# Hybrid decoder layer on eight cores: where the fifth row's norm, the result rows and the short pass of the 31 taps stand, and how long LayerNorm's banks are held

## The chip, the cores and the metric

The program runs on all 8 cores of one Trainium2 chip. Each core takes one prompt sequence (2048 rows of 1024) and one eighth of the sample group (16 sequences of 8 steps, one tile of 128 rows). The cores exchange nothing. The metric is device time in microseconds of the slowest core. Engines are named as in the profile: PE (TensorE), PEld (its weight loads), DVE (VectorE), ACT (ScalarE), POOL (GpSimd), SP (SyncE, which here only starts DMAs).

## The reference

One layer for both groups, all weights shared:

```
u = rmsnorm(x) @ w_in                      # [conf_val | conf_gate | q k v | z | beta | a]
c = swish(layernorm(causal_conv31(conf_val * sigmoid(conf_gate))))      # 512 channels
q, k, v = silu(causal_conv4(qkv)); q, k L2-normed; beta, decay from b, a
o = chunked gated delta rule over 4 heads of 128 (chunks solved by powers of a triangular matrix)
x = x + concat(c, rmsnorm(o) * silu(z)) @ w_out
x = x + (silu(gate) * val) @ w_down,  [gate|val] = causal_conv3(rmsnorm(x) @ w_up)   # 2 x 2816
x = x + (p @ w_ple) * sigmoid(x @ w_ple_gate)
y = rmsnorm(x)
```

The convolution's histories and the delta rule's final states are returned as well.

## The kernel before, in words

Rows are worked in tiles of 128 (called rows or tiles, `t`) and in four blocks: `BLOCKS = [(3, 1), (4, 0), (4, 0), (5, 0)]`, prompt tiles and sample tiles. Block 3 has a fifth tile, which does not fit in the 512 columns of a PSUM bank, so each of its projections runs over two ranges, 512 and 128 columns (`rngs`).

One list of units, `schedule()`, is written out by hand, and each of the five engine programs walks the same list and issues its own share of each unit, so a unit's place in the list is its place in every engine's queue. For block b the list has: `projections(b)` (glu, q k v, z, the convolutions, LayerNorm), then the delta rule's steps of block b (`delta_steps`) interleaved with dense work. That dense work is the feed-forward part of the block before (`ffn_units(b - 1, extra)`: 11 groups of `up` and `fconv`, 24 `down` units for four tiles, then `pt`, `normf`, `normb`, the gate `ple` in two halves h = 0 and 1, and the result `finsq`, `finrstd`, `fin`), with `extra` = `norm_units(b + 1)`, the load (`xa`), square sum (`nsq`, ACT), inverse root (`nrstd`, POOL), scaling (`nscale`, DVE) and transposition (`normb`, PE, then DVE) of the next block's input tiles, spread among the `down` units. Then `wout` of block b, and the next block. So block 1's gate stands in the loop of block 2, together with the norms of block 3's five tiles; the load of the fifth tile (`xa`, SP) goes into the buffer of the third and waits for its `nscale`.

The PSUM banks are handed out by `Banks.take` in the order of PE's list: a counter walks a ring and skips banks that are held. Ring "all" is the banks 0 to 7 and serves the projections and `wout` (and everything of block 0), ring "dense" is 0 to 4 and serves feed-forward and gate, ring "delta" is 5 to 7. PE waits before its first matmul into a bank until the bank's last readers are done. `held` keeps a bank out of the walk: the four banks of a 31-tap pass from its first to its last tap, `qn` (the norms of q and k), `gc`, and LayerNorm's two, `lnm` and `lnq`. LayerNorm of a range is seven pieces (`ln`, piece 0 to 6); PE's piece is 2, ACT reads `lnm` in piece 3 (lines 1156 and 1157), DVE reads `lnq` in piece 3 (line 1442), and piece 4 is the next unit of it.

The 31 taps (`cconv`, line 753) are 32x32 matmuls, 496 for a pass, in four groups of 8 taps (`g`), the last of 7. Block 3 has two passes: 512 columns, its four groups behind the first four q k v columns, and 128 columns, all four groups behind column 6. Columns 8 to 11 are v.

Line 962 is `up`, 1001 `down`, 1027 and 1032 the gate's two products, 664 the projections q k v z, 949 `wout`, 638 the transposes of `normb`, 1064 `nsq`, 1264 the gate's sigmoid on ACT, 1271 `finsq`, 1629 and 1631 DVE's product and addition behind the gate (1629 empties the bank `pe`), 1648 the result row on DVE, 1576 DVE's addition that empties `wout`'s banks, 1652 POOL's inverse roots, 1668 the weight groups' loads (three buffers `wr`; one 1 MB load for each group of 512 columns), issued from POOL's queue.

Of the kernel before, what the change touches and what calls it, by code (L numbers as in the profile page):

```python
# [10 lines left out]
ALU = mybir.AluOpType  # L11
# [19 lines left out]
LASTB = len(BLOCKS) - 1  # L31
# [45 lines left out]
def projections(b):  # L77
# [5 lines left out]
    if b and passes(b) > 1:  # L83
        conv[6] = [("cconv", b, 1, g) for g in range(4)]
    for c in range(16 if b else 12):
# [100 lines left out]
def ffn_units(b, extra):  # L186
# [9 lines left out]
    out.append((4 * nt, [("fconv", b, 10)] + ([("upout", b, 10)] if ns or b == LASTP else [])))  # L196
    late = []
    for h in range(2):
        for g in range(3):
            for t in range(nt):  # L200
                late.append(((8, 8, 6)[g] * 4, [("down", b, h, g, t)]))
# [10 lines left out]
    for t in range(nt):  # L212
        if t + 1 < nt:
            out.append((8, [("normb", b, t + 1, "ple")]))
        if t + 2 < nt:
            out.append((0, [("normf", b, t + 2, "ple")]))
        out.append((40, [("ple", b, t, 0)]))
    out.append((40, [("ple", b, 0, 1)]))
# [121 lines left out]
def build_once(counts, banks):  # L340
# [206 lines left out]
    def yrow(t):  # L547

        return xa[t % 2]
# [60 lines left out]
    def pe_program(pe):  # L610
# [15 lines left out]
        for u in schedule():  # L626
# [102 lines left out]
            elif kind == "cconv":  # L729
# [17 lines left out]
                for j in range(g * 8, min(g * 8 + 8, CK)):  # L747
                    for turn in range(SIDE):
                        for i in range(SIDE):
# [4 lines left out]
                            if j == CK - 1 and turn == SIDE - 1 and p == (1 if ns else r):  # L754
                                ins.then_inc(*fills("cconv", b, i, r))
                                banks.held.discard(banks.of[("cconv", b, i, r)][0])
            elif kind == "ln" and u[2] == 3:
                for name in ("lnm", "lnq"):
# [514 lines left out]
    def dve_program(dve):  # L1273
# [6 lines left out]
        for u in schedule():  # L1280
# [342 lines left out]
            elif kind == "ple":  # L1623
# [7 lines left out]
                dve.tensor_tensor(out=xrow(t)[:, hs], in0=xrow(t)[:, hs], in1=s[:], op=ALU.add).then_inc(*sig("xple", b, t, h))  # L1631
            elif kind == "fin":
                t = u[2]
                sm = small[:, 25 + t * 4:29 + t * 4]
                dve.wait_ge(*done("frst", b, t))
                dve.wait_ge(*done("gfin", 0))
                dve.wait_ge(*done("xple", b, t, 1))
                if t >= 2:
                    dve.wait_ge(*done("y_out%d" % (t - 2), b))
                else:  # L1640
                    for tt in range(sum(BLOCKS[b - 1]) if b == LASTB else 0):
                        dve.wait_ge(*done("y_out%d" % tt, b - 1))
                    for tt in range(sum(BLOCKS[b + 2]) if b + 2 <= LASTB else 0):
                        dve.wait_ge(*done("hb", b + 2, tt, "mix"))
                    for q in range(4 if b < LASTB else 0):
                        dve.wait_ge(*done("usave", b, 10, q))
                    dve.wait_ge(*filled("fconv", b, 10, 3, last_range(b)))
                dve.scalar_tensor_tensor(out=yrow(t), in0=xrow(t), scalar=sm[:, 3:4], in1=gfin_bc[:], op0=ALU.mult, op1=ALU.mult).then_inc(*sig("y", b, t))

    def pool_program(pool):  # L1650
# [22 lines left out]
        for u in schedule():  # L1673
# [198 lines left out]
            elif kind == "finrstd":  # L1872
                t = u[2]
                pool.wait_ge(*done("fss", b, t))
                pool.tensor_scalar(out=small[:, 26 + t * 4:27 + t * 4], in0=small[:, 25 + t * 4:26 + t * 4], scalar1=1.0 / D, scalar2=EPS, op0=ALU.mult, op1=ALU.add).then_inc(*sig("fms", b, t))
                pool.wait_ge(*done("fms", b, t))
                pw(small[:, 28 + t * 4:29 + t * 4], small[:, 26 + t * 4:27 + t * 4], 1).then_inc(*sig("frst", b, t))

    def sp_program(sp):
        stores = []  # L1880
        for u in schedule():
# [47 lines left out]
            elif kind == "fin":  # L1929
                t = u[2]  # L1930
                dst = y_s if t >= npt else y_p[(first_tile(b) + t) * 128:(first_tile(b) + t + 1) * 128, :]
                sp.wait_ge(*done("y", b, t))
                sp.dma_start(out=dst, in_=yrow(t)).then_inc(*landed("y_out%d" % t, b))
# [101 lines left out]
```

## Time and profile before

| | |
|---|---|
| median of 3 runs | 1633.07 us (1541.35 to 1651.99) |
| profiled execution | 1537.98 us, of it the span of the slowest core 1536.9 us |
| spans of the cores | 1520.2 to 1536.9 us |
| busy: PE, DVE, ACT, POOL | 1227.6, 731.5, 557.9, 345.0 us |
| mean granted TensorE clock | 0.911 to 0.918 |
| DMA | 154.34 MB by the core's queues, mean 100 GB/s |

The profile is of one execution, on its slowest core, core 3; times are from the start of its span. The busy share of PE counts overlapped matmuls. A bracket in a timeline row is the time that the engine stood idle just before it, and what released it.

### The profile page before, as it was taken

Reading aid. Unit: us, or ns where it says so; the run is one execution under the profiler, and the core shown is the slowest. Engines: PE = TensorE matmul, PEld = TensorE weight load, DVE = VectorE, ACT = ScalarE, POOL = GpSimd, SP = SyncE. Lnnn points to the kernel's source line nnn. Section 1 sums busy time; section 2 is a strip of 40 time slices with the busy share of each in tenths; the row PEclk is TensorE's granted clock in tenths of the full one; section 3 lists DMA queues with packets and bytes.
Section 4 is the critical chain, followed back from the end, with each engine's and each line's share of the span. In section 5 each row is a group of like instructions: output and inputs, shape, how many; then the busy total and the mean of one; then the engine's idle time right before and its main releaser. Section 6 shows DMA issues by size and latency. Waiting matters only on the chain.

```text
span 1536.9 us, 41051 instructions; the slowest of 8 cores (1520.2 to 1536.9 us)
## 1 busy us (share of the span) xinstructions
PE 1227.6 (80%) x14740; PEld 701.0 (46%) x14740; DVE 731.5 (48%) x1309; ACT 557.9 (36%) x1080; POOL 345.0 (22%) x859
## 2 busy tenths in 40 slices
PE   3786554886989888968999869857888898799896
PEld 1444444443555543435555435534555543455442
DVE  3344556433556455244665635223666556333225
ACT  2443341236334323254544133336444333223104
POOL 4411144112333211113232102003233101212000
PEclk9999656898999999989999979879999999899998
DMA  7831015732645596534554966213444486455361
GB/s 146 163 71 36 3 42 176 166 61 52 116 89 97 108 182 167 98 68 73 103 91 97 169 140 143 52 30 63 84 84 85 92 145 185 78 98 102 70 123 69
DMA packets 31202, 154.34 MB, mean 100 GB/s; under 512 B 3872, under 2 KB 8992, under 8 KB 17184
## 3 DMA queue, kind: packets, MB, share of 16 engines
q0 software_dynamic: 18720, 113.94, 41.8%
q1 hardware_dynamic: 12288, 37.77, 7.1%
q8 instruction: 127, 2.08, 0.5%
q14 instruction: 67, 0.55, 0.1%
HBM read 250.81 MB, written 15.55 MB: 173 GB/s over the span
## 4 chain that ended last, share of the span: by engine, by line
PE 68%; issue 12%; DVE 8%; ACT 8%; DMA 3%; POOL 1%; DVEq 0%; ACTq 0%; SPq 0%; POOLq 0%
PE pb L962 20%; PE pb L1001 10%; PE pb L664 7%; PE pb L949 4%; PE pb L753 3%; PE pb L984 3%; PE pb L1027 2%; PE pb L649 2%; PE pb L653 2%; PE pb L830 2%; PE pb L777 2%; PE pb L849 1%; PE pb L638 1%; PE pb L782 1%; PE pb L835 1%
## 5 line engine op out<-in xcount | busy, mean ns | idle before, releaser
L962 PE MATMUL pb<-hTf,wr 128*128 128x512 bf16 x1408 | 334.5, 383 | 6.0 <-issue 2.3
L962 PEld LDWEIGHTS pb<-hTf,wr 128*128 128x128 bf16 x1408 | 130.8, 99 | 144.2 <-issue 16.9
L1001 PE MATMUL pb<-wr,uniA 128*128 128x512 bf16 x704 | 165.3, 387 | 12.4 <-DVE uniA L1615 7.4
L664 PE MATMUL pb<-hTa,wr 128*128 128x512 bf16 x512 | 140.2, 428 | 24.9 <-ACT sig L1157 16.2
L1001 PEld LDWEIGHTS pb<-wr,uniA 128*128 128x128 bf16 x704 | 67.6, 99 | 87.5 <-issue 17.9
L1668 POOL DMA_DIRECT2D wr<-w_up x44 | 25.8, 587 | 325.7 <-PE pb L962 215.2
L1200 ACT ACTIVATE PTm<-pb 128x512 bf16<-128x512 f32 x102 | 60.8, 596 | 100.6 <-PE pb L830 100.3
L664 PEld LDWEIGHTS pb<-hTa,wr 128*128 128x128 bf16 x512 | 52.3, 108 | 95.5 <-issue 58.0
L1615 DVE SCALAR_TENSOR_TENSOR uniA<-pb,consts_sb,sig 128x512 bf16<-128x512 f32 x88 | 62.0, 746 | 56.1 <-ACT sig L1252 56.1
L638 PE MATMUL pb<-ident_b,hb 128*128 128x128 bf16 x408 | 35.5, 238 | 63.1 <-DVE hb L1306 51.6
L1482 DVE CAST Pm<-pb 128x512 bf16<-128x512 f32 x85 | 58.3, 685 | 49.0 <-PE pb L835 49.0
L1487 DVE TENSOR_TENSOR Rm<-Rm,pb 128x512 bf16<-128x512 bf16 x102 | 69.2, 679 | 25.4 <-PE pb L849 25.3
L1252 ACT ACTIVATE sig<-pb,consts_sb 128x512 f32<-128x512 f32 (+1 forms) x110 | 63.7, 620 | 47.7 <-PE pb L984 40.4
L1243 ACT ACTIVATE uniC<-pb 128x512 bf16<-128x512 f32 (+1 forms) x66 | 37.1, 562 | 109.9 <-PE pb L962 109.8
L1027 PE MATMUL pb<-wr,hTf 128*128 128x512 bf16 x256 | 64.7, 399 | 3.3 <-ACT hTf L1069 3.3
L1793 POOL TENSOR_TENSOR kbe<-tmk,cf 128x512 bf16<-128x512 bf16 x17 | 17.6, 1037 | 219.3 <-ACT tmk L1188 219.3
L638 PEld LDWEIGHTS pb<-ident_b,hb 128*128 128x128 bf16 x408 | 28.7, 107 | 72.9 <-issue 69.2
L830 PE MATMUL pb<-PTm,Pm 128*128 128x128 bf16 x340 | 35.2, 229 | 29.2 <-DVE Pm L1482 23.2
L1592 DVE CAST uniC<-pb 128x512 bf16<-128x512 f32 (+1 forms) x66 | 42.3, 641 | 27.6 <-PE pb L962 25.4
L753 PE MATMUL pb<-cbp,dgc 32*32 32x512 bf16 (+2 forms) x2480 | 39.1, 354 | 19.7 <-issue 18.6
L849 PE MATMUL pb<-Rm,PTm 128*128 128x128 bf16 x408 | 43.1, 233 | 6.3 <-DVE Rm L1487 6.1
L1456 DVE TENSOR_TENSOR Em<-Em,cf 128x512 f32<-128x512 f32 x17 | 11.8, 692 | 76.1 <-ACT Em L1182 76.1
(356 smaller groups left out, 2302.8 us busy)
## 6 DMA issues: line engine op xcount, KB each, us to landing
wr<-w_up POOLq DMA_DIRECT2D x44, 1024.0 KB, 8.8
wr<-w_in POOLq DMA_DIRECT2D x24, 1024.0 KB, 9.3
wr<-w_down POOLq DMA_DIRECT2D x16, 1024.0 KB, 8.8
wr<-w_pg POOLq DMA_DIRECT2D x8, 1024.0 KB, 10.2
y_p<-uniC SPq DMA_DIRECT2D x16, 512.0 KB, 2.7
uniC<-x_p SPq DMA_DIRECT2D x13, 512.0 KB, 7.0
uniA<-x_p SPq DMA_DIRECT2D x13, 512.0 KB, 18.7
wr<-w_down POOLq DMA_DIRECT2D x8, 768.0 KB, 8.3
```

The lines of the kernel that those rows point to most:

```text
L638: ins = pe.transpose(ob[:, kc * 128:(kc + 1) * 128], hbs[t % 2][:, kc * 128:(kc + 1) * 128], ident_b[:])
L664: ins = pe.matmul(o[:, 0:c1 - c0], lhsT=w[:, kc, (c % 4) * 128:(c % 4 + 1) * 128], rhs=hta(c0, c1)[:, kc, :], start=kc == 0, stop=kc == 7)
L753: ins = pe.matmul(o, lhsT=dgc[quad(i), kin, j, :], rhs=x, start=j == 0, stop=j == CK - 1)
L830: ins = pe.matmul(o[:, tcols(h)], lhsT=P[:, h, :], rhs=PT[:, h, :], start=True, stop=True)
L949: ins = pe.matmul(o, lhsT=mix(t * 128, t * 128 + 128)[:, kc, :], rhs=half[:, kc, :], start=kc == 0, stop=kc == 7)
L962: ins = pe.matmul(o[:, 0:c1 - c0], lhsT=wbuf(("wu", b, i))[:, kc, q * 128:(q + 1) * 128], rhs=htf(c0, c1)[:, kc, :], start=kc == 0, stop=k ...
L1001: ins = pe.matmul(bank("down", b, h, t), lhsT=act_rows(t * 128, t * 128 + 128)[:, k0 + kk, :], rhs=wbuf(("wd", b, h, g))[:, kk, :], start= ...
L1027: ins = pe.matmul(o, lhsT=htf(t * 128, t * 128 + 128)[:, kc, :], rhs=wbuf(("wp", b, h))[:, kc, :], start=kc == 0, stop=kc == 7)
L1200: act.activation(out=hb4(PTm[lvl % 3][:]), in_=bank("lT", b, t, lvl), func=AF.Identity).then_inc(*drains("lT", b, t, lvl))
L1252: act.activation(out=sg[a][:, 0:c1 - c0], in_=bank("fconv", b, i, a, r)[:, 0:c1 - c0], func=AF.Silu, bias=fbT[:, 2 * i + a:2 * i + a + 1]) ...
L1487: dve.tensor_tensor(out=hb4(Rm[lvl % 2][:]), in0=hb4(Rm[(lvl - 1) % 2][:]), in1=bank("rup", b, t, lvl), op=ALU.add).then_inc(*drains("rup" ...
L1615: dve.scalar_tensor_tensor(out=act_rows(c0, c1)[:, 2 * i + a, :], in0=bank("fconv", b, i, 2 + a, r)[:, 0:c1 - c0], scalar=fbT[:, 22 + 2 * ...
```

## The change

1. The four units of the fifth tile's norm (`nsq`, `nrstd`, `nscale`, `normb` of tile 4 of block 3) leave the 24 `down` units of block 1 and stand each behind one unit of the gate's first half. The other norm units of block 3 are 15 and not 19, and are spread over the same 24 `down` units by the same formula.
2. The result row of blocks 0, 1 and 2 is made by POOL in two instructions (row times inverse root, then times the gain) and not by DVE in one. Block 3's stays on DVE, under a semaphore of its own.
3. PE's list gives back LayerNorm's two banks at piece 4 and not at piece 3, in all blocks.
4. The 128-column pass of block 3's taps stands behind columns 9, 10 and 11 (one group, one, two) and not behind column 6, and its four banks are held from the first of these to the last.

```diff
     if b and passes(b) > 1:
-        conv[6] = [("cconv", b, 1, g) for g in range(4)]
+        conv.update({9: [("cconv", b, 1, 0)], 10: [("cconv", b, 1, 1)], 11: [("cconv", b, 1, 2), ("cconv", b, 1, 3)]})
...
     late = []
+    fifth = extra[-4:] if b + 2 <= LASTB and sum(BLOCKS[b + 2]) % 2 else []
+    extra = extra[:len(extra) - len(fifth)]
...
-        out.append((40, [("ple", b, t, 0)]))
+        out.append((40, [("ple", b, t, 0)] + (fifth[t] if t < len(fifth) else [])))
...
-            elif kind == "ln" and u[2] == 3:
+            elif kind == "ln" and u[2] == 4:
                 for name in ("lnm", "lnq"):
                     banks.held.discard(banks.of[(name, b, u[3])][0])
...
-            elif kind == "fin":
+            elif kind == "fin" and b == LASTB:
...
+            elif kind == "fin" and b < LASTB:
+                t = u[2]
+                sm = small[:, 25 + t * 4:29 + t * 4]
+                pool.wait_ge(*done("frst", b, t))
+                pool.wait_ge(*done("gfin", 0))
+                pool.wait_ge(*done("xple", b, t, 1))
+                if t >= 2:
+                    pool.wait_ge(*done("y_out%d" % (t - 2), b))
+                else:
+                    for tt in range(sum(BLOCKS[b + 2]) if b + 2 <= LASTB else 0):
+                        pool.wait_ge(*done("hb", b + 2, tt, "mix"))
+                    for q in range(4):
+                        pool.wait_ge(*done("usave", b, 10, q))
+                    pool.wait_ge(*filled("fconv", b, 10, 3, last_range(b)))
+                pool.tensor_scalar(out=yrow(t), in0=xrow(t), scalar1=sm[:, 3:4], scalar2=None, op0=ALU.mult).then_inc(*sig("yx", b, t))
+                pool.wait_ge(*done("yx", b, t))
+                pool.tensor_tensor(out=yrow(t), in0=yrow(t), in1=gfin_bc[:], op=ALU.mult).then_inc(*sig("y", b, t))
...
-                sp.wait_ge(*done("y", b, t))
+                sp.wait_ge(*done("y_last" if b == LASTB else "y", b, t))
```

## Rows read from the trace of the kernel before

**Rows 1.** The page, part 4: shares of the chain that ended last
```profile
PE 68%; issue 12%; DVE 8%; ACT 8%; DMA 3%; POOL 1%; DVEq 0%; ACTq 0%; SPq 0%; POOLq 0%
```

**Rows 2.** Waits of PE, whole span: us in total, times, longest
```profile
PE pb L638 <- DVE hb L1306: 51.6, 13, 12.8
...
PE pb L664 <- ACT sig L1157: 16.2, 3, 6.2
...
PE pb L949 <- DVE sig L1629: 11.5, 3, 5.2
...
PE pb L777 <- ACT sig L1157: 2.8, 1, 2.8
```

**Rows 3.** The chain that ended last, in order of time: start, us, what
```profile
879.73 11.22 DMA uniC<-x_p
```

**Rows 4.** Timeline of PE, 855 to 945: start, us, work, [idle before]
```profile
894.49 1.01 PE L638 MATMUL pb<-ident_b,hb 128*128 128x128 bf16 x8 [12.82 <-DVE hb L1306]
...
900.18 3.23 PE L1027 MATMUL pb<-wr,hTf 128*128 128x512 bf16 x8 [0.67 <-ACT hTf L1069]
```

**Rows 5.** Timeline of ACT, 855 to 945
```profile
891.09 1.06 ACT L1064 ACTIVATE sqt<-uniC 128x1024 bf16<-128x1024 f32 x1 [15.72 <-DMA uniC<-x_p]
...
904.78 0.60 ACT L1264 ACTIVATE sig<-pb 128x512 f32<-128x512 f32 x1
```

**Rows 6.** Windows of core 3: ..., PEclk, DMA share, GB/s last
```profile
885.00:890.00 5.00, 0.00 (x0) 0.00 (x0) 0.00 (x0) 0.00 (x0) 0.00 (x0) 0.50 0.96 224
```

**Rows 7.** Timeline of PE, 938 to 1078, block 3's projections
```profile
998.82 2.21 PE L753 MATMUL pb<-cbp,dgc 32*32 32x128 bf16 x241
...
1003.68 1.27 PE L753 MATMUL pb<-cbp,dgc 32*32 32x128 bf16 x128 [2.66 <-issue]
...
1008.80 1.46 PE L753 MATMUL pb<-cbp,dgc 32*32 32x128 bf16 x127 [3.85 <-issue]
...
1012.38 3.44 PE L664 MATMUL pb<-hTa,wr 128*128 128x512 bf16 x8 [2.12 <-issue]
...
1029.88 3.23 PE L664 MATMUL pb<-hTa,wr 128*128 128x512 bf16 x8 [3.67 <-ACT sig L1157]
```

**Rows 8.** Timeline of PE in block 0, 126 to 168
```profile
160.50 0.48 PE L817 MATMUL pb<-ident_b,A_bf 128*128 128x128 bf16 x3 [2.23 <-issue]
```

**Rows 9.** Timeline of PE, 648 to 712, block 2's projections
```profile
693.68 0.46 PE L777 MATMUL pb<-gU,Ms_p 128*128 128x128 f32 x2 [3.38 <-ACT szT L1104]
```

**Rows 10.** Timeline of PE, 560 to 640, block 0's gate to block 1's wout
```profile
597.77 3.57 PE L949 MATMUL pb<-qkvT,mixT 128*128 128x512 bf16 x8 [5.18 <-DVE sig L1629]
...
612.20 1.89 PE L949 MATMUL pb<-wr,mixT 128*128 128x512 bf16 x8
...
622.53 1.89 PE L649 MATMUL pb<-hTa,wr 128*128 128x512 bf16 x8
```

**Rows 11.** Timeline of ACT, 560 to 640
```profile
595.21 1.06 ACT L1271 ACTIVATE sqt<-xt 128x1024 bf16<-128x1024 f32 x1 [1.73 <-DVE xt L1631]
```

**Rows 12.** Timeline of DVE, 560 to 640
```profile
593.57 0.69 DVE L1629 TENSOR_TENSOR sig<-sig,pb 128x512 f32<-128x512 f32 x1 [0.43 <-ACT sig L1264]
```

**Rows 13.** Timeline of POOL, 560 to 640
```profile
590.12 0.56 POOL L1652 TENSOR_TENSOR small<-small,mhalf 128x1 f32<-128x1 f32 x1
...
600.72 0.60 POOL L1668 DMA_DIRECT2D wr<-w_in  x1
```

**Rows 14.** DMA issues of 590 to 620: KB each, median us from issue to landing
```profile
wr<-w_in POOLq DMA_DIRECT2D x2, 1024.0 KB, 9.0
```

**Rows 15.** Groups of POOL: busy us, mean ns | idle before
```profile
L1818 POOL TENSOR_TENSOR xt<-kdec,Bsel 128x1024 bf16<-128x1024 bf16 x4 | 7.6, 1892 | 0.0
...
L1803 POOL MEMSET xt<- 128x2176 bf16 x1 | 1.9, 1931 | 0.0
```

**Rows 16.** Timeline of DVE, 477 to 482
```profile
478.67 1.50 DVE L1554 TENSOR_TENSOR on_bf<-o_sb,uniS 128x512 bf16<-128x512 f32 x1 [1.30 <-POOL uniS L1652]
```

**Rows 17.** Timeline of POOL, 477 to 482
```profile
478.48 1.14 POOL L1798 TENSOR_TENSOR Rm<-Rm,ident_b 128x512 bf16<-128x512 bf16 x1
```

More of the change, by code:

```diff
@@ L1640, in dve_program @@
                 else:
-                    for tt in range(sum(BLOCKS[b - 1]) if b == LASTB else 0):
+                    for tt in range(sum(BLOCKS[b - 1])):
                         dve.wait_ge(*done("y_out%d" % tt, b - 1))
[L1643 to L1646, printed above, removed]
                     dve.wait_ge(*filled("fconv", b, 10, 3, last_range(b)))
-                dve.scalar_tensor_tensor(out=yrow(t), in0=xrow(t), scalar=sm[:, 3:4], in1=gfin_bc[:], op0=ALU.mult, op1=ALU.mult).then_inc(*sig("y", b, t))
+                dve.scalar_tensor_tensor(out=yrow(t), in0=xrow(t), scalar=sm[:, 3:4], in1=gfin_bc[:], op0=ALU.mult, op1=ALU.mult).then_inc(*sig("y_last", b, t))
     def pool_program(pool):
```

## The prediction, made before the changed kernel ran

> **What bounds the kernel now.** I read first the chain that ended last: 68% of it is PE, another 12% PE's own issue, and DVE and ACT hold 8% each [rows 1]. So the end is set by PE and its gaps, and a change to another engine counts only where PE waits for it. Second, the list of PE's waits. Four of its entries touch the change: 51.6 us for `hb` in 13 waits, the longest 12.8; 16.2 us for ACT's line 1157 in three; 11.5 us for DVE's line 1629 in three, at the starts of `wout`; and 2.8 us at line 777 [rows 2]. Third, the timelines around these four, and the engine that each names.
>
> **Level.** My sum is made against the profiled execution, 1537.98 us with a span of 1536.9. The median shown is 1633.07, 95 above it; of the three runs one, 1541.35, is near the profile and two are far above. The terms below are time on PE, and hold at either level.
>
> **Part 1, the fifth row's norm.** The load of tile 4 goes into tile 2's buffer, leaves at 879.73 and takes 11.22 us [rows 3]. ACT idles 15.72 for it and squares at 891.09; PE waits 12.82, transposes at 894.49, and the gate's first product starts at 900.18 [rows 4, 5]. After the change nothing ahead of the gate waits for that load: PE goes on at about 881.7 (894.49 less 12.82), and the first product stands near 887.4. What is moved: one square sum (1.06 on ACT), one inverse root on POOL, one scaling on DVE and eight transposes on PE (1.01); all of it is still done, now behind the gate's first half. The square sum stands behind the first sigmoid, which was 4.6 behind the first product (904.78 against 900.18), so at about 892: 1 us after the load landed. What can eat the gain: the DMA engines are 0.96 busy at 885 to 890 [rows 6], and POOL, no longer held by tile 4's root, issues the 1 MB of `w_out` some 13 us earlier, into the same stretch, which may put the load back by 0 to 3 us, on ACT ahead of the second tile's sigmoid. The other 15 units are spread wider over the 24 `down` units, so that rows 2 and 3 are done a little later (0.3). Bounds 9 to 12.8; I take 11.5, near the wait itself.
>
> **Part 4, the short pass.** It starts at 998.82 and the next projection at 1012.38: 13.56 us, of which 8.63 is gaps of issue (2.66, 3.85, 2.12) and 4.9 work [rows 7]. The 496 matmuls remain, so about 5 us is paid again. The gaps may be gone when the pass is cut in three with columns between: the four groups of the long pass do so, and of block 0's three such places one has a gap of 2.23 [rows 8], the others about half; or they may come whole. 0 to 8.6, I take 3 (three places of about 1). The 3.67 us before 1029.88, for ACT's line 1157, goes, since LayerNorm of the first range is then not queued behind column 6's pass [rows 7]. It adds a wait: four banks held from column 9 on, where `lnm` and `lnq` of the second range or `qn` hold more, leave a ring of three, and a v column then waits for ACT to empty the one before; queued behind it are the following v and z columns, and behind ACT's four evictions the products of z. I count 2 us (two evictions), and 1 more where LayerNorm's second pair leaves the delta ring one bank. 13.56 + 3.67 − 5 − 3 − 2 − 1 = 6.2, which I take as 6.5, since most of the projections here run at the lower level of the clock (3.44 and 3.23 for eight matmuls that take 1.89 elsewhere, [rows 7, 10]), and shorter gaps give a little of that back. Bounds: 0, with all gaps back and a wait of 6; 12, with none.
>
> **Part 3, LayerNorm's banks.** In block 0 the 2.8 at line 777 [rows 2] is a bank given back to the ring at piece 3 while ACT still reads it; held one piece longer, it is skipped: 2.5 back, 0 to 2.8. In blocks 1 and 2 two waits for line 1157 of about 6.2 each (16.2 in rows 2 less block 3's 3.7) are of that kind, but there DVE reads the other bank in the same piece, so that the first of them stays partly, at most 2.5 each is to be had, and the taker of the skipped bank meets another: block 2's first delta product waits 3.38 for a z eviction already now [rows 9], and with the walk moved by two, z's banks fall on the delta ring's three. Between 0 and 5 for both, I take 0.5, nearest to the row that shows the collision.
>
> **The walk of the banks, moved by part 3.** Each block holds two banks one unit longer, and the counter skips them, so that what follows stands two banks further. Followed through the code, `wout` of block 1 begins on bank 0 and not 4, of block 2 on 0 and not 2, of block 3 on 2 and not 4. Bank 4 is the last gate tile's, which DVE's line 1629 empties last. This is the 5.18 wait at 597.77; from the gate's end, 592.59, to the last `wout` product at 612.20 there are 19.6 us, where eight products, seven steps of 1.73, need 12.1 [rows 10]: 7.5 to be had, part of it the lower clock after the wait (3.57). The two other waits of this entry are 6.3 together [rows 2], of which I count 5.6. Gross 13. Against it stands part 2.
>
> **Part 2, the result row on POOL.** For DVE it frees nothing that PE waits for: DVE idled 0.43 ahead of line 1629 [rows 12], since the cycle there is ACT's and DVE's, 3.37 a tile (sigmoid, product, addition, square sum after 1.73 idle, [rows 11]). So by itself it is worth 0. On POOL a product of 128x1024 took 1.89 in bf16 and a memset of 2176 took 1.93 [rows 15]; no fp32 product of that size is in the trace. I estimate 2.1 for the second instruction and 1.05 for the first, 3.2 together, plus 0.9 for the root (0.19 and 0.56 with their gap): 4.1 a tile against the cycle of 3.37. POOL falls behind by about 3 us in four tiles, and the last row must be done before the next weight load is issued: about 607 instead of 600.72 [rows 13]. Such a load lands after 9.0 [rows 14], at about 616; its weights are used at 622.53 [rows 10], less the 7.5 of the walk, 615. One late microsecond, three times. And DVE's addition with both inputs in SBUF may be held by POOL's instruction: at 478.67 an operation of 0.68 took 1.50 on DVE, while POOL worked at 478.48 for 1.14 [rows 16, 17]. That is 0.8, seen once, so I count 0.6 a tile for three tiles at the first boundary and nothing where ACT is later. 13 − 3 − 2 = 8. Bounds −6 (held wholly through both instructions) and 13.
>
> The Trainium skill ("GPSIMD Engine Reference", Key points) says that GpSimd shares its SBUF interfaces with VectorE and contends with VectorE's instructions that have two SBUF inputs; it speaks against part 2, and the 1.50 against 0.68 agrees with it; by it the result is rival 1. Its section on performance versus the Vector engine gives 4497 ns for an fp32 `tensor_tensor` of 2048; half of that is an estimate of 2.2 for the second instruction, by which the sum would lose 0.1 a row more.
>
> **Sum.** 11.5 + 6.5 + 2.5 + 0.5 + 8 = 29, so 1538 − 29 = 1509.
>
> **The rivals.** 1. *The port decides part 2.* DVE's line 1631 starts while POOL is inside a result row and is held to its end, so that POOL's 3.2 enters the cycle: 3.37 becomes about 6.2, 2.8 more for each of three tiles, 8.5 at a boundary, shared among the boundaries by what the new walk hides. The walk's 8 becomes −3: 1520. For it, rows 16 and 17; against it, that POOL's row stands only behind the square sum and root, where DVE is in its next product from PSUM. 2. *Only the first part pays.* Taps bring their gaps with them, the skipped banks meet the next ones: 1538 − 12 = 1526. For it, rows 8 and 9. 3. *All gross gains arrive*: 12.8 + 12 + 2.8 + 0.5 + 13 = 41, 1497. For it, that POOL idles at these places (2.5 between roots). 4. *Slower: POOL's queue.* The weight loads of the next projections stand behind four result rows. With a row of y us, the load leaves at 590.7 + 4(y + 0.9) and lands 9.0 later; from y above 5 it is later than the use at 622.53. At y = 9 it lands at 639.3, 16.8 late at each of three boundaries, 50 against the other parts' 21: 1567. It makes the kernel slower than before from y = 6.6, where it is 7 late three times, twice what rows 15 give, which only long holds by DVE could make. 5. *The change doesn't do what it says*: the walk lands on banks as late as before. That is within rival 2.
>
> **How the numbers follow.** The forecast has 0.5, with 1497 to 1526 as its own range (the terms' bounds taken together, not all at one end); rival 1 0.19, rival 2 0.11, rival 3 0.15, rival 4 0.05. On this alone the range would be 1497 to 1526. The three runs shown lie at two levels, and the time on record may be a median at the upper one, where 1633 less 3 to 29 is 1604 to 1630; I give that 0.3, too much to leave out, so the high end is 1630. A measurement of this kernel can tell about 2% from no change, 31 us here, 1507: of the forecast two fifths lie below, with rival 3 makes 0.35 faster, 0.60 within, 0.05 slower.
>
> **What would show it.** Part 1: no wait of PE for line 1306 at the gate above 2 us; the square sum of tile 4 within 2 us of the first sigmoid. Part 4: the time from column 6 to column 7 down by 13, and the gaps around columns 9 to 11 summed. Part 3: no wait at line 777 for 1157. Walk: `wout`'s first product within 1 us of the gate's end at three places. Part 2: POOL's two instructions' mean, the mean of line 1631 (0.69 now), the time of the weight load behind the last result. The prediction is wrong if the fp32 product on POOL takes over 4 us, if line 1631 grows beyond 1.5, or if a new wait of over 5 us appears at block 3's v columns.

## The result, and the profile after

The changed kernel is slower. Its time is 1.0113 of the time before, with a 95% interval of 1.0076 to 1.0151, which is 17 us. The median of its six executions is 1557.57 us, that of six executions before is 1542.3 (the 1633.07 ahead is the median of the first three of these, of which two were slow executions, as the 1601.67 of the changed kernel was, where cores 0 to 3 had a granted clock of 0.86 against 0.91 on the others; such executions are left out of every comparison below). I had forecast 1509. The change of 1.1% is below the 2% bound, but clear of zero and on the other side. The measured time lies in the range that I gave, but only because that reached up for the level of the executions, not for this cause; the range that the terms alone gave, 1497 to 1526, is missed.

The profile is of one execution of the changed kernel. I read core 3, as before. From line 197 on the code of PE, ACT and DVE is shifted by two lines (line 1027 is now 1029, 949 is 951, 1629 is 1631, 1576 is 1578), POOL's roots are at line 1650, its weight loads at 1666, and its two instructions for a result row at 1890 and 1892.

First a table which shows where the time went. A stretch lasts from the end of the last product named by one row to the end of the last product named by the next, read from PE's timeline on each core. Each number is the median of the eight cores, in us.

| stretch | before | change |
|---|---|---|
| block 1's q k v z (664), after its `glu` | 75.1 | 78.4 |
| block 1's gate (1027), after its `down` | 41.7 | 32.8 |
| `wout` of block 1 (949) | 21.8 | 14.2 |
| block 2's `glu` (649) | 13.8 | 28.1 |
| `wout` of block 2 | 16.7 | 14.2 |
| block 3's `glu` | 18.8 | 32.8 |
| block 3's q k v z | 103.6 | 98.4 |
| `wout` of block 3 | 25.3 | 34.5 |

The chain that ended last, by engine (the profile's page, of core 1, the slowest), shows the new member, POOL, with 4% where [rows 1] has 1%:

```profile
PE 64%; issue 12%; DVE 8%; ACT 7%; DMA 4%; POOL 4%; DVEq 0%; ACTq 0%; POOLq 0%; SPq 0%
```

Three stretches grew by 14.3, 14.0 and 9.2 us, 37.5 together. They are the three places where the gate of blocks 0, 1 and 2 is followed by the next block's `wout`, and so the three at which POOL makes result rows. The first two lie between a block's gate and the end of the next block's `glu`, the third in block 3's `wout`, behind block 2's gate. Everything else that moved by more than 2 us, but the first row, became shorter.

At the first of them POOL is the engine to look at (its timeline, start, us, work):

```profile
590.34 2.88 POOL L1890 TENSOR_SCALAR uniC<-xt,small 128x1024 f32<-128x1024 f32 x1 [0.84 <-POOL small L1650]
...
593.37 2.71 POOL L1892 TENSOR_TENSOR uniC<-uniC,gfin_bc 128x1024 f32<-128x1024 f32 x1
...
597.92 2.85 POOL L1890 TENSOR_SCALAR uniC<-xt,small 128x1024 f32<-128x1024 f32 x1 [0.85 <-DVE xt L1633]
...
611.30 2.85 POOL L1890 TENSOR_SCALAR uniC<-xt,small 128x1024 f32<-128x1024 f32 x1 [0.36 <-POOL small L1650]
...
614.30 2.35 POOL L1892 TENSOR_TENSOR uniC<-uniC,gfin_bc 128x1024 f32<-128x1024 f32 x1
...
616.59 0.63 POOL L1666 DMA_DIRECT2D wr<-w_in  x1
...
617.63 0.57 POOL L1650 TENSOR_TENSOR small<-small,mhalf 128x1 f32<-128x1 f32 x1
```

A result row takes 2.85 and 2.35 us in its two instructions, not the 3.2 together that I had estimated, and with its root the period is 6.7 us. The last row ends at 616.6. Only then the next weight load leaves (616.59; it was 600.72 in [rows 13]), and only then POOL makes the first root of the rows that `wout` has produced (617.63). What these roots are made from, ACT's square sums, was there before (ACT's timeline, first and third row):

```profile
599.60 0.19 ACT L1066 ACTIVATION_READ_ACCUMULATOR sqt<-xt 128x1 f32 x1
...
616.07 0.19 ACT L1066 ACTIVATION_READ_ACCUMULATOR sqt<-xt 128x1 f32 x1
```

So the first root stood for 17.8 us behind nothing but POOL's own queue.

DVE at the same place:

```profile
603.44 1.29 DVE L1578 TENSOR_TENSOR xt<-uniA,pb 128x512 f32<-128x512 f32 x2 [5.00 <-POOL uniC L1892]
...
610.12 1.28 DVE L1578 TENSOR_TENSOR xt<-uniA,pb 128x512 f32<-128x512 f32 x2 [5.40 <-POOL uniC L1892]
...
618.37 0.75 DVE L1308 TENSOR_SCALAR hb<-xt,small 128x1024 bf16<-128x1024 f32 x1 [6.96 <-POOL small L1650]
```

DVE's addition that empties `wout`'s banks (1578) writes into the row which POOL is still reading, and waits for it, 5.00 and 5.40 us. This is the wait on `y` of the block before. It stood in the old kernel too, where DVE itself had made the row and it cost nothing. At 618.37 the scaling waits for POOL's root.

PE, the engine that ends last:

```profile
591.25 1.89 PE L951 MATMUL pb<-qkvT,mixT 128*128 128x512 bf16 x8
...
603.33 1.89 PE L951 MATMUL pb<-wr,mixT 128*128 128x512 bf16 x8
...
610.96 3.57 PE L651 MATMUL pb<-hTa,wr 128*128 128x512 bf16 x8 [4.96 <-DVE xt L1578]
...
619.97 0.89 PE L640 MATMUL pb<-ident_b,hb 128*128 128x128 bf16 x8 [2.57 <-DVE xt L1578]
...
628.24 1.89 PE L651 MATMUL pb<-hTa,wr 128*128 128x512 bf16 x8 [2.08 <-DMA wr<-w_in]
```

The walk of the banks did what was forecast: `wout` starts without a wait, where 5.18 us stood in [rows 10], and its eighth product is at 603.33, 8.9 us earlier than before. Then PE waits 4.96 for a bank of DVE's addition, 2.57 for the next and 2.08 for the late weights. The eight products behind the first wait take 3.57 us instead of 1.89; the granted clock of 610.9 to 614.5 is 0.50. On seven of the eight cores there is such a wait for weights, of 1.4 to 4.1 us.

The two instructions in POOL's groups, and DVE's addition with both inputs in SBUF, in DVE's groups:

```profile
L1890 POOL TENSOR_SCALAR uniC<-xt,small 128x1024 f32<-128x1024 f32 x12 | 34.5, 2875 | 6.9 <-POOL small L1650 3.0 <-DVE xt L1633 2.4 <-PE pb L1034 1.5
...
L1892 POOL TENSOR_TENSOR uniC<-uniC,gfin_bc 128x1024 f32<-128x1024 f32 x12 | 29.2, 2435 | 1.8
```
```profile
L1633 DVE TENSOR_TENSOR xt<-xt,sig 128x512 f32<-128x512 f32 x32 | 22.2, 692 | 3.3
```

The addition has a mean of 692 ns, the same as before the change. It was not held to a degree that the mean shows.

The fifth row. PE and ACT at block 1's gate, and the load in the list of DMA issues (core 3, 880 to 905):

```profile
893.28 3.52 PE L1029 MATMUL pb<-wr,hTf 128*128 128x512 bf16 x8 [0.88 <-ACT hTf L1071]
...
903.72 3.42 PE L1029 MATMUL pb<-wr,hTf 128*128 128x512 bf16 x8 [2.00 <-ACT hTf L1071]
```
```profile
901.30 1.06 ACT L1066 ACTIVATE sqt<-uniC 128x1024 bf16<-128x1024 f32 x1 [2.53 <-DMA uniC<-x_p]
```
```profile
uniC<-x_p SPq DMA_DIRECT2D x1, 512.0 KB, 13.9
```

The gate's first product is at 893.28, 6.9 us earlier than in [rows 4], although the last `down` product ahead of it ends 6.8 us later than before (885.4 against 878.6), mostly from the loss at the first boundary: the 12.82 wait is gone. But the load took 13.9 us instead of 11.22, ACT waited 2.53 for it ahead of the second tile's sigmoid, and PE 2.00.

The short pass, PE's timeline of block 3's projections (answering to [rows 7]):

```profile
1024.66 1.28 PE L755 MATMUL pb<-cbp,dgc 32*32 32x128 bf16 x128 [1.71 <-DVE uniA L1358]
...
1028.82 1.22 PE L755 MATMUL pb<-cbp,dgc 32*32 32x128 bf16 x123 [0.43 <-issue]
...
1032.40 0.82 PE L666 MATMUL pb<-hTa,wr 128*128 128x512 bf16 x3 [1.18 <-issue]
...
1037.61 1.43 PE L755 MATMUL pb<-cbp,dgc 32*32 32x128 bf16 x124 [2.84 <-issue]
...
1043.66 0.18 PE L726 MATMUL pb<-ones_b,uniS 128*128 128x1 bf16 x1 [4.42 <-issue]
```

The gaps of issue are 0.43, 1.18, 2.84 and 4.42, 8.9 us; they were 8.63. They moved with the pass; the 4.42, behind its last group at line 726, stands on no core of the kernel before.

Of PE's waits on this core:

```profile
PE pb L640 <- DVE hb L1308: 49.8, 14, 11.2
...
PE pb L951 <- DVE sig L1631: 1.5, 1, 1.5
```

The entries for ACT's line 1157 (16.2 and 2.8 in [rows 2]) are gone altogether, and that for the product behind the gate is 1.5 instead of 11.5.

### The profile page after: what moved, and what is told of

It is laid out like the page before. It is cut to its first block, busy times and chain, and to the rows that moved or that the text cites. A ratio compares the mean times of both kernels' runs of the same rounds, so it can differ in the third digit from the quotient of the medians.

```text
span 1554.4 us, 41075 instructions; the slowest of 8 cores (1535.0 to 1554.4 us)
## 1 busy us (share of the span) xinstructions
PE 1240.5 (80%) x14740; PEld 699.3 (45%) x14740; DVE 717.1 (46%) x1297; ACT 559.4 (36%) x1080; POOL 413.1 (27%) x883
## 3 DMA queue, kind: packets, MB, share of 16 engines
q8 instruction: 127, 2.08, 0.5%
## 4 chain that ended last, share of the span: by engine, by line
PE 64%; issue 12%; DVE 8%; ACT 7%; DMA 4%; POOL 4%; DVEq 0%; ACTq 0%; POOLq 0%; SPq 0%
PE pb L964 20%; PE pb L1003 10%; PE pb L666 7%; PE pb L755 3%; PE pb L986 3%; PE pb L1029 2%; PE pb L832 2%; POOL uniC L1890 2%; PE pb L651 2%; PE pb L655 2%; PE pb L779 1%; PE pb L851 1%; PE pb L951 1%; PE pb L837 1%; PE pb L640 1%
## 5 line engine op out<-in xcount | busy, mean ns | idle before, releaser
L964 PEld LDWEIGHTS pb<-hTf,wr 128*128 128x128 bf16 x1408 | 131.6, 99 | 143.9 <-issue 17.8
L640 PE MATMUL pb<-ident_b,hb 128*128 128x128 bf16 x408 | 34.5, 234 | 63.9 <-DVE hb L1308 49.8
L832 PE MATMUL pb<-PTm,Pm 128*128 128x128 bf16 x340 | 35.8, 232 | 28.1 <-DVE Pm L1484 22.8
L1594 DVE CAST uniC<-pb 128x512 bf16<-128x512 f32 (+1 forms) x66 | 42.3, 642 | 29.2 <-PE pb L964 29.2
L755 PE MATMUL pb<-cbp,dgc 32*32 32x512 bf16 (+2 forms) x2480 | 42.0, 372 | 16.4 <-issue 13.9
L1631 DVE TENSOR_TENSOR sig<-sig,pb 128x512 f32<-128x512 f32 x34 | 23.4, 688 | 60.7 <-ACT sig L1266 60.7
L1666 POOL DMA_DIRECT2D wr<-w_down x24 | 14.0, 584 | 132.2 <-PE pb L1003 63.9
```

The source lines that it names most:

```text
L640: ins = pe.transpose(ob[:, kc * 128:(kc + 1) * 128], hbs[t % 2][:, kc * 128:(kc + 1) * 128], ident_b[:])
L755: ins = pe.matmul(o, lhsT=dgc[quad(i), kin, j, :], rhs=x, start=j == 0, stop=j == CK - 1)
L832: ins = pe.matmul(o[:, tcols(h)], lhsT=P[:, h, :], rhs=PT[:, h, :], start=True, stop=True)
L964: ins = pe.matmul(o[:, 0:c1 - c0], lhsT=wbuf(("wu", b, i))[:, kc, q * 128:(q + 1) * 128], rhs=htf(c0, c1)[:, kc, :], start=kc == 0, stop=k ...
```

## The experiments

All ratios are against the kernel before on the same chip, with 95% intervals. I turn them into us with 1538. The table holds the medians of the stretches; what came out of it is told below, kernel by kernel.

| kernel | gate 1 | wout 1 | glu 2 | wout 2 | glu 3 | wout 3 | ratio |
|---|---|---|---|---|---|---|---|
| before | 41.7 | 21.8 | 13.8 | 16.7 | 18.8 | 25.3 | 1 |
| change | 32.8 | 14.2 | 28.1 | 14.2 | 32.8 | 34.5 | 1.0113 |
| e1 rows on DVE | 32.6 | 14.2 | 13.8 | 14.2 | 18.8 | 20.6 | 0.9845 |
| e2 rows only | 41.3 | 21.7 | 21.5 | 16.7 | 30.5 | 34.6 | 1.0203 |
| e3 fifth row only | 32.6 | 21.1 | 13.8 | 16.7 | 18.8 | 25.2 | 0.9920 |
| e4 taps only | 41.5 | 21.7 | 13.8 | 16.7 | 18.8 | 19.2 | 0.9972 |
| e5 banks only | 40.3 | 14.2 | 13.8 | 14.2 | 18.8 | 25.0 | 0.9953 |
| e6 wait on first product | 32.8 | 14.2 | 28.1 | 14.2 | 32.8 | 34.2 | 1.0111 |
| e7 first product only | 33.0 | 14.2 | 19.6 | 14.2 | 20.7 | 21.9 | 0.9893 |
| e8 POOL busy | 33.2 | 18.3 | 25.1 | 16.2 | 30.9 | 35.8 | 1.0132 |
| e9 behind the result's roots | 32.7 | 14.2 | 27.6 | 14.2 | 32.9 | 35.1 | 1.0141 |
| e10 behind the load | 33.8 | 14.2 | 26.6 | 14.2 | 32.6 | 34.3 | 1.0114 |
| e15 behind the next roots | 31.3 | 14.2 | 13.8 | 14.2 | 18.8 | 20.6 | 0.9849 |
| e13 two rows on POOL | 32.3 | 14.2 | 20.7 | 14.2 | 26.5 | 27.4 | 1.0003 |
| e12 fifth row later, not transposed | 28.8 | 14.2 | 13.8 | 14.2 | 18.8 | 20.6 | 0.9814 |
| e14 fifth row later | 30.0 | 14.2 | 13.8 | 14.2 | 18.8 | 20.6 | 0.9809 |

**The four parts, alone and without the rows.** The first four kernels are cut from the change's own diff. e1 takes part 2 out, POOL's unit of two instructions, and leaves DVE's one for all blocks:

```diff
-            elif kind == "fin" and b < LASTB:
...
+                dve.scalar_tensor_tensor(out=yrow(t), in0=xrow(t), scalar=sm[:, 3:4], in1=gfin_bc[:], ...)
```

> Parts 1, 3 and 4 as in the change, the result rows back on DVE in one instruction. Theory (POOL's rows stand in the way of the next block: DVE's addition behind wout waits for them, and POOL's own roots and weight loads are queued behind them): the trace of the change loses 14.6, 13.5 and 9.1 us at the three boundaries that this alone explains; without them the gains of the rest stay, and the kernel is faster than before by 10 to 22 us, 1516 to 1528 against 1538, and 30 to 40 below the changed kernel. Rival (the taps' pass and the held banks cost the time): it stays near the changed kernel, above 1545.

Measured: 0.9845 (0.9816 to 0.9874), 1514 us. The three other parts make the kernel 24 us faster, and part 2 takes 41 back. The three stretches stand at 13.8, 18.8 and 20.6. Its PE and POOL at the first boundary (core 3, as in all timelines below):

```profile
593.35 1.89 PE L951 MATMUL pb<-qkvT,mixT 128*128 128x512 bf16 x8
...
607.97 1.89 PE L651 MATMUL pb<-hTa,wr 128*128 128x512 bf16 x8
...
611.42 0.61 PE L640 MATMUL pb<-ident_b,hb 128*128 128x128 bf16 x8
```
```profile
601.65 0.60 POOL L1670 DMA_DIRECT2D wr<-w_in  x1
...
606.28 0.56 POOL L1654 TENSOR_TENSOR small<-small,mhalf 128x1 f32<-128x1 f32 x1
```

POOL makes the first root at 606.28, and PE transposes the row that hangs on it at 611.42, without a wait. This is the due time which my sum had not looked at.

> Only part 2, the result rows on POOL, all else as before. Theory: slower than before by 20 to 30 us, more than the whole change; DVE's addition behind wout waits about 5 us for POOL's row at tiles 1 and 2 of each boundary. Rival (it is the taps and the banks): within 5 us of before.

e2 has only part 2's hunks of the diff. Measured: 1.0203 (1.0167 to 1.0240), 31 us slower, as the theory had it. The parts do not quite add: 0.9845 times 1.0203 is 1.0045, and the change measured 1.0113. The missing 10 us are the walk's: with POOL late, PE's earlier `wout` only means a longer wait behind it. `wout` and `glu` together are 43.2 in e2 and 42.3 in the change at the first place, 47.2 and 47.0 at the second, and the third has 34.6 and 34.5: POOL sets the end of each, whatever the walk had won ahead of it.

> Only part 1, the fifth tile's norm behind the gate's first half. In the trace of the change the gate began 13.7 us earlier and ended 5.1 later in its own length, so 8 to 9 us faster than before (1529). My forecast had 11.5 (1526.5). Rival (the load only moves the wait): 0 to 3 us.

e3 has only part 1's two hunks (`fifth` cut from `extra`, placed behind `ple`). Measured: 0.9920 (0.9894 to 0.9946), 12 us faster; the gate's stretch went from 41.7 to 32.6. A little more than expected, at what my forecast had (11.5).

> Only part 4, the short pass behind columns 9, 10 and 11. The gaps of issue came back in the trace of the change (10.6 us summed against 8.63), so a gain of at most 3 us by the first range's wait: 1535. My forecast had 6.5 (1531.5). Rival (the held banks cost more than the pass pays): 1540 to 1550.

e4 has only the line of part 4 (`conv.update({9: ..., 10: ..., 11: ...})`). Measured: 0.9972 (0.9950 to 0.9994), 4 us faster. Its stretches say more than the sum: block 3's q k v z is 98.3 against 103.6 (5.3), and `wout` of block 3 is 19.2 against 25.3 (6.1), while block 2's `up` and `down`, 195.2 against 192.3, lost 2.9. The cores' spans spread by 17 us here, so I don't take the pieces as closer than a few us. One of PE's waits shows, with e5 below, which part did what in block 3:

```profile
1000.35 3.32 PE L664 MATMUL pb<-hTa,wr 128*128 128x512 bf16 x8 [3.65 <-ACT sig L1157]
```

In e4 this wait for ACT's line 1157 is still there, though the pass no longer stands ahead of it, and the wait for line 1629 at the start of block 3's `wout` is gone.

> Only part 3, LayerNorm's banks held one piece longer. The whole of the other parts without the rows measured 0.9845, fifth row 0.992, taps 0.997: if effects add, part 3 has 0.9955, 7 us faster (1532). My forecast had 2.5 + 0.5 + 13 gross of the walk, 16 in all (1522). Rival (the waits only move to other banks): 0 to 2 us.

e5 has only part 3:

```diff
-            elif kind == "ln" and u[2] == 3:
+            elif kind == "ln" and u[2] == 4:
```

Measured: 0.9953 (0.9933 to 0.9973), 7 us faster, as expected from the others. `wout` of blocks 1 and 2 gain 7.6 and 2.5, `wout` of block 3 only 0.3. The waits for ACT's line 1157 are gone from PE's list, and the wait for line 1629 ahead of block 3's `wout` has stayed:

```profile
1279.60 3.44 PE L949 MATMUL pb<-qkvT,mixT 128*128 128x512 bf16 x8 [4.84 <-DVE sig L1629]
```

So the walk to another bank at block 3 comes from part 4, and the end of the 3.67 us wait in block 3's projections from part 3. In block 0, from its last `glu` product to its last `wout` product, e5 has 164.1 against 167.3, about what the 2.81 us wait at line 777 had cost there. Yet block 1's q k v z became 78.1 from 75.1 and block 1's `up` 122.3 from 119.7. One wait came back as another: in block 1 PE waited 6.24 for line 1157 before, and in e5 and the changed kernel 5.88, on every core, for the tile that DVE's line 1358 writes (kernel before, then the change):

```profile
354.98 7.90 PE L664 MATMUL pb<-hTa,wr 128*128 128x512 bf16 x24 [6.24 <-ACT sig L1157]
```
```profile
358.98 1.94 PE L687 MATMUL pb<-uniA,dgq 32*32 32x512 bf16 x64 [5.88 <-DVE uniA L1358]
```

**Who waits for POOL?** In the change two things can carry the loss: DVE waits for the row itself, and POOL's own later work stands behind four rows. e6 shortens the first alone, at a place that is free of a race, as POOL's second instruction no longer reads the row:

```diff
-                    dve.wait_ge(*done("y", b - 1, t))
+                    dve.wait_ge(*done("yx", b - 1, t))
```

> The changed kernel, but DVE's addition behind wout waits for POOL's first instruction of the result row (the last that reads the row) and not for the second: released 2.4 us earlier a tile. If DVE's wait for the rows sets the loss, 3 boundaries x 2.4 us or more come back, 1546 to 1550. If POOL's own queue sets it (roots and weight loads behind four result rows), nothing or up to 3 us, 1554 to 1558.

Measured: 1.0111 (1.0087 to 1.0135), no gain. The wait for the row ends 2.4 us earlier a tile, and the three places stay as they were.

> The changed kernel with the second of POOL's two instructions taken out: the gain is left out of the result rows of blocks 0, 1 and 2. A row costs POOL 2.9 us, a little under the 3.2 that I had estimated for both, and the period falls from 6.7 to about 4.2 us, so POOL's last row ends 10 us earlier at each boundary. If the size of the row is what failed, this comes out where my forecast's terms less the missed taps would put it, 1515 to 1530. If any row on POOL costs what was measured, above 1545.

```diff
-                pool.wait_ge(*done("yx", b, t))
-                pool.tensor_tensor(out=yrow(t), in0=yrow(t), in1=gfin_bc[:], op=ALU.mult)...
```

Measured, with the gain left out of the rows: 0.9893 (0.9854 to 0.9933), 7 us above e1 and 34 below the change. With 2.85 us a row instead of 5.3 the three stretches are 19.6, 20.7 and 21.9. PE at the first boundary:

```profile
601.73 0.61 PE L640 MATMUL pb<-ident_b,hb 128*128 128x128 bf16 x8 [0.55 <-DVE xt L1578]
...
608.64 2.83 PE L651 MATMUL pb<-hTa,wr 128*128 128x512 bf16 x8 [2.35 <-DMA wr<-w_in]
```

0.55 us for the bank, and 2.35 for the weights: at this size of a row it is mainly the weight load that is late here, as I had reckoned for 3.2.

> The result rows on DVE as in e1_rows_on_dve, and POOL does two instructions of the same size, type and place on the gain's row into a spare tile that only the next block's decay waits for. So nobody waits for the rows, but POOL's roots and weight loads stand behind them. If POOL's queue sets the loss: 25 to 40 us above e1_rows_on_dve, 1540 to 1555. If it is DVE's wait for the rows: within 8 us of e1_rows_on_dve.

```diff
+                pool.tensor_scalar(out=spare, in0=gfin_bc[:], scalar1=sm[:, 3:4], scalar2=None, op0=ALU.mult)...
+                pool.tensor_tensor(out=spare, in0=spare, in1=gfin_bc[:], op=ALU.mult)...
```

Measured: 1.0132 (1.0105 to 1.0158), 44 us above e1, so a loss as large comes without anybody waiting for the rows. But it was no clean cut: DVE's own result rows need POOL's result roots, and these now stood behind the spare rows. It also showed DVE and POOL lengthening each other, which DVE's additions in the change had not. DVE's and POOL's groups, and one pair that overlapped:

```profile
L1654 DVE SCALAR_TENSOR_TENSOR uniC<-xt,small,gfin_bc 128x1024 f32<-128x1024 f32 x16 | 24.1, 1508 | 42.5 <-POOL small L1658 42.0 <-DVE xt L1637 0.4
```
```profile
L1892 POOL TENSOR_SCALAR gE<-gfin_bc,small 128x1024 f32<-128x1024 f32 x12 | 41.8, 3485 | 5.0 <-POOL small L1658 5.0
```
```profile
589.11 1.89 DVE L1654 SCALAR_TENSOR_TENSOR uniC<-xt,small,gfin_bc 128x1024 f32<-128x1024 f32 x1 [0.17 <-DVE xt L1637]
```
```profile
588.35 3.31 POOL L1892 TENSOR_SCALAR gE<-gfin_bc,small 128x1024 f32<-128x1024 f32 x1 [0.42 <-POOL small L1658]
```

DVE's one-instruction row, with two inputs in SBUF, has a mean of 1508 ns here and 1282 in e1, and POOL's first instruction 3485 against 2875. Each is longer where both run; that this is not the loss is shown by e9, where nearly all spare work stands behind DVE's rows.

**Which of POOL's later work?** The same busy time, three spare rows in one go, moved along POOL's list: behind the result's last root (e9), behind the next weight load (e10), behind the last root of the rows that `wout` makes (e15).

```diff
+                for n in range(3):
+                    pool.tensor_scalar(out=spare, in0=gfin_bc[:], scalar1=small[:, 28:29], scalar2=None, op0=ALU.mult)...
+                    pool.tensor_tensor(out=spare, in0=spare, in1=gfin_bc[:], op=ALU.mult)...
```

> As e1_rows_on_dve, but POOL does three spare rows (two instructions each, 16 us in all) in one go behind the fourth root of the result, so DVE's result rows and wout's additions wait for nothing of POOL's, and POOL comes free for the next weight load and the next block's roots at the same moment as in the change (about 16 us late). If these late loads and roots set the loss: 25 to 40 us above e1_rows_on_dve (1540 to 1555). If it is what DVE waits for (rows in the change, result roots in e8): within 10 us of e1_rows_on_dve.

Measured: 1.0141 (1.0105 to 1.0176). The loss is whole: 27.6, 32.9, 35.1. Nobody waits for the rows here, and DVE's result rows wait for no root that is late.

> As e9, but the three spare rows stand one place further on: behind the next weight load, ahead of the first root of the rows that wout makes. The load leaves in time, roots and the loads behind them are as late as in e9. If the first load is what is late: close to e1_rows_on_dve (within 10 us). If the roots (and the second load) are: as e9.

Measured: 1.0114 (1.0087 to 1.0142): the load in time gives back at most 4 us of 45, and the two intervals overlap. POOL's and PE's timelines of e10, and one entry of PE's list of waits:

```profile
601.83 0.60 POOL L1674 DMA_DIRECT2D wr<-w_in  x1
...
616.53 2.34 POOL L1726 TENSOR_TENSOR gE<-gE,gfin_bc 128x1024 f32<-128x1024 f32 x1
...
619.43 0.57 POOL L1658 TENSOR_TENSOR small<-small,mhalf 128x1 f32<-128x1 f32 x1
```
```profile
609.88 1.89 PE L655 MATMUL pb<-hTa,wr 128*128 128x512 bf16 x8
...
621.78 1.01 PE L640 MATMUL pb<-ident_b,hb 128*128 128x128 bf16 x8 [10.01 <-DVE xt L1582]
```
```profile
PE pb L655 <- DVE xt L1582: 11.1, 1, 11.1
```

The load is out at 601.83, the first root is at 619.43, and PE, which has gone on to 611.8, stands 10.01 us until the scaling that needs this root, and the addition behind it on DVE, are done. The 11.1 is the same wait at the second place. The second weight load leaves late as well (621.30), but on none of the eight cores does PE wait for weights.

> As e9 and e10, with the three spare rows (16 us of POOL) behind the last root of the rows that wout makes: those roots and the first two weight loads are in time, only what follows them is late. If the late roots are the cause: at most 10 us above e1_rows_on_dve, 0.985 to 0.991 of before. If POOL's busy time as such or the later loads are: above 1.005.

Measured: 0.9849 (0.9823 to 0.9876), the same as e1. The timelines of e15:

```profile
600.63 0.56 POOL L1658 TENSOR_TENSOR small<-small,mhalf 128x1 f32<-128x1 f32 x1
...
611.96 2.85 POOL L1728 TENSOR_SCALAR gE<-gfin_bc,small 128x1024 f32<-128x1024 f32 x1
```
```profile
605.77 0.61 PE L640 MATMUL pb<-ident_b,hb 128*128 128x128 bf16 x8
```

The roots are in time (600.63 for a row that PE transposes at 605.77), and 16 us of POOL's time behind them cost nothing, although the weight load behind these leaves late too, at 629.22. So late roots alone are enough for the whole loss. In the change itself DVE's wait for the rows and the late weight load lie beside them: e6 gives back nothing when the first is made shorter, and e10, in which nobody waits for rows, almost nothing with the load in time. What the wait for the rows would cost with the roots in time, and what a late first load alone would cost, was not tried.

> The change with result rows 0 and 1 on POOL and rows 2 and 3 on DVE. POOL is done with its rows about 604 and has the last root at 605, not 611: by POOL's queue a third to a half of the loss of the change against e1_rows_on_dve (42 us) or less, 1518 to 1536. If any use of POOL here costs the whole: above 1545.

```diff
-            elif kind == "fin" and b == LASTB:
+            elif kind == "fin" and (b == LASTB or u[2] >= 2):
```

Measured: 1.0003 (0.9984 to 1.0022), 24 us above e1; my upper end was 1536, it is 1538. Half of the rows cost more than half of the loss, since DVE's rows 2 and 3 now wait for POOL's roots behind POOL's rows: at the first boundary DVE idles 7.33 us for one, and the additions of `wout` stand behind it. So it doesn't show how the loss grows with the number of rows, only that two rows don't fit into POOL's idle time either.

**The fifth row's missing microseconds.** e12 and e14 are e1 with the fifth tile's units one unit of the gate later.

```diff
-        out.append((40, [("ple", b, t, 0)] + (fifth[t] if t < len(fifth) else [])))
+        out.append((40, [("ple", b, t, 0)] + (fifth[t - 1] if 1 <= t <= len(fifth) else [])))
```

> As e1_rows_on_dve, with the four norm units of the fifth tile one unit later in the gate (behind tiles 1, 2, 3 and the first unit of the second half). In the change the load landed only at 901.3, 2.5 us after the first sigmoid, and held ACT, and the gate was 5.1 us longer than before. If that wait is the cause, 2 to 5 us faster than e1_rows_on_dve: 1511 to 1514. Rival (the gate is longer for the half clock after its first waits): no difference.

e12 measured 0.9814 (0.9793 to 0.9835). In it the fifth tile's transposition was left out, as the last unit had been appended one list too deep, so I ran it again whole.

> As e12 (the fifth tile's units one unit later in the gate, rows on DVE), with its transposition in its place behind the first unit of the second half. The transposition is 0.6 us of PE, so if the load's landing is the cause this is within 2 us of e12 (0.9814 of before) and 2 to 5 us faster than e1_rows_on_dve; if e12 gained only by what was not issued, it is at e1_rows_on_dve (0.9845).

Measured: 0.9809 (0.9780 to 0.9837), 1509 us, the fastest of all. The gate's stretch is 30.0, and 29.1 to 30.4 on the eight cores, where e1 has 32.6 and 29.5 to 35.1. ACT's timeline of e14:

```profile
877.23 0.61 ACT L1266 ACTIVATE sig<-pb 128x512 f32<-128x512 f32 x1
...
877.71 1.07 ACT L1066 ACTIVATE sqt<-uniC 128x1024 bf16<-128x1024 f32 x1
```

The square sum follows the sigmoid at once, without the wait of 2.53. The intervals of e14 and e1 overlap. The stretch shows 2.6 us against e1, and 1.3 against e15, whose fifth row stands as in e1 (31.3), so I take it as 1 to 3 us.

## Why the prediction was wrong, by its own steps

**Part 2 is the step that failed.** It stands in the prediction as "3.2 together", "one late microsecond, three times", and it took 5 us off the sum. It cost 41. Two things were wrong in it. The price of a row: I estimated 1.05 us for POOL's first instruction, with a bf16 product and a memset as the nearest rows, and it takes 2.85, more than the second one with its two tensors (2.35; I had 2.1). So the row is 5.3 and the period 6.7 against the cycle of 3.37. And the due time: I asked only when the weight load is wanted (622.53), not when the next block's roots are, which stand right behind it in POOL's queue and were not named at all. With my own formula POOL comes free at 590.7 + 4(5.3 + 0.9) = 615.5 (616.6 in the trace); against 622.53 less 9.0 for the landing this is 2 us late, at three places 6, and by it the change would still have come out faster, at 1538 − 21 + 6 = 1523. So the price alone doesn't explain the sign. The roots do: in e1 the root is done at 606.8, 13.5 us behind `wout`'s first product (593.35), and in the changed kernel at 618.2, 27.0 behind it (591.25). That is 13.5 us late, and the places grew by 14.3, 14.0 and 13.9 over e1. On the way PE also waits for DVE's additions, runs its next products at the lower level of its clock (granted 0.50), and then waits for the weights. e9, e10 and e15 show late roots to be enough for the whole, e7 shows the size: with 2.85 us a row the cost is 7 us, near the 5 that I had for 3.2 and the port.

The Trainium skill ("GPSIMD Engine Reference", Key points) says that for elementwise work VectorE is structurally about twice as fast. The estimate by its section on performance, 2.2 us for the second instruction, agrees with the 2.35 to 2.71 of the trace. For the whole row the trace has 5.3 us on POOL and 1.28 on DVE, four times, since it needs two instructions there and the first is dearer than the second; here the measurement decides, and not the factor of two.

**The rivals.** Rival 4, POOL's queue, was right in its place and in the sign, and had a chance of 0.05. What it names in that queue, the weight load, was not the term (e10), and so its point of decision, 6.6 us a row, was too high. Part 2's loss of 41 came at 5.3, and made the whole slower than before although the other parts were 24 us faster. Rival 1, the port, didn't decide here: line 1631's operation kept its 692 ns, and e8, where the two engines do lengthen each other, is not slower than e9, where the spare rows stand behind DVE's. The 1.50 against 0.68 that spoke for it did not return in the additions. Rivals 2 and 3 don't describe what happened.

**Part 1** was right in size: 11.5 forecast, 12 alone. The load came later than taken, with the square sum 3.1 us behind the first sigmoid (901.30 against 898.18) where I had set 2; by e14 this costs 1 to 3 us.

**Part 4** was right in its sum at block 3's projections (6.5 forecast, 5.2 measured in the change, 5.3 alone) and wrong in its terms: the gaps came back whole (8.9 against the 3 that I took). The 3.67 us for line 1157, which I had put to this part, is not in it either: in e4 the wait is still there (3.65), and part 3 takes it away. So the sum held by luck, and where the 5.3 us come from stays open. My ground for small gaps was misread too: the long passes have gaps of issue of 2.43, 2.01, 1.30 and 1.07 in the kernel before. Alone the whole part gave 4 us.

**Part 3 and the walk.** The walk was right for blocks 1 and 2: 7.5 forecast for the first, 7.6 measured; for blocks 2 and 3 together 5.6 forecast, 2.5 and 4.7 measured in e1. But block 3's I had put down to part 3, which alone gives 0.3 there; part 4 alone gives 6.1. The waits at line 1157 went as said. Block 0's 2.5 arrived (3.2 in e5, 2.1 in the change, with about as much between cores); the 0.5 for blocks 1 and 2 did not: block 1's projections lost 3.0, where the wait of 6.24 made room for one of 5.88.

## What to carry to other kernels

An engine that idles is not free work space if other engines wait for small results that stand behind in its queue: list, for the engine that takes the work over, everything that it issues next and when each is wanted, not only the first item. If work is moved between engines, a wait that an engine had on itself becomes a wait across engines. Price the instruction in its own form (operation, type, operands) before the move, as an estimate from the nearest rows can be off by almost three.

## What the runs showed that I had not expected

On POOL a product of 128x1024 fp32 with a scalar from a column took 2.85 us, and one of two fp32 tensors 2.35, so the form with fewer tensors is the dearer here. One with bf16 took 1.89 [rows 15]. Three spare rows at each boundary, 16 us of POOL's time, cost nothing behind the next roots (e15, 0.9849 against 0.9845) and 45 us ahead of them (e9, 1.0141).
